# A two-layer backbone block: norm sums in column tiles and chunk by chunk, roots on a quarter of the columns, key projections first

**Profiler page.** One profiled execution on the slowest core, in us unless ns is written; L12 is line 12 of the kernel. 1 busy time (PEld: TensorE's weight loads), 2 busy tenths in 40 slices (PEclk: granted clock), 3 DMA queues, 4 the chain that ended last, 5 costly groups with the idle time before them and its releaser, 6 DMA issues.

```text
span 1597.0 us, 21892 instructions
## 1 busy us (share of the span) xinstructions
PE 1428.5 (89%) x7973; PEld 1192.4 (75%) x7974; DVE 864.8 (54%) x1204; ACT 699.0 (44%) x1084; POOL 171.1 (11%) x145
## 2 busy tenths in 40 slices
PE   6759999988999999999758897779999999999986
PEld 3537778765788878888456666779898988898875
DVE  1456766635333242333535455337778887887443
ACT  3235656523321122121334444237666676676331
POOL 0002222200321312122002221000000000000000
PEclk8889999999999999999878888859999999999997
DMA  9043433452322243222013436218898998989430
GB/s 366 7 158 106 133 115 124 152 165 53 103 82 87 62 131 105 80 76 96 0 53 106 132 106 211 80 45 307 274 325 300 325 322 305 313 306 322 132 121 28
DMA packets 119673, 252.06 MB, mean 158 GB/s; under 512 B 7968, under 2 KB 81952, under 8 KB 118560
## 3 DMA queue, kind: packets, MB, share of 16 engines
q1 hardware_dynamic: 119584, 250.81, 47.2%
HBM read 249.74 MB, written 1.05 MB: 157 GB/s over the span
## 4 chain that ended last, share of the span: by engine, by line
PE 65%; DVE 16%; DMA 8%; ACT 6%; issue 4%; SPq 0%; POOL 0%; DVEq 0%; ACTq 0%; POOLq 0%
PE bank L1560 63%; DMA m_raw<-in_moe 6%; DVE m_lo L1467 4%; ACT m_hi L973 2%; DVE sq L1081 2%; DMA first_w<-in_ada 1%; DVE h_lo L1074 1%; DMA ada_raw<-in_ada 1%; DVE rstd L1058 1%; DVE pl_lo L1165 1%; PE bank L1869 1%; DVE w_lo L1053 1%; PE bank L1678 1%; DVE h_lo L1174 1%; DVE mw_lo L1179 1%
## 5 line engine op out<-in xcount | busy, mean ns | idle before, releaser
L1467 DVE TENSOR_TENSOR m_lo<-m_raw,m_hi 128x1536 fp32r<-128x1536 f32 (+1 forms) x192 | 309.4, 1621 | 101.7 <-ACT m_hi L973 100.2
L973 ACT CAST m_hi<-m_raw 128x1536 fp32r<-128x1536 f32 (+1 forms) x192 | 263.0, 1374 | 146.6 <-DMA m_raw<-in_moe 83.2
L1560 PE MATMUL bank<-h_hi,w_hi 128*128 128x512 f32 (+2 forms) x544 | 215.3, 396 | 47.5 <-DVE h_lo L1074 30.0
L1560 PE MATMUL bank<-h_hi,w_lo 128*128 128x512 f32 (+2 forms) x544 | 213.0, 392 | 0.0
L1560 PE MATMUL bank<-h_lo,w_hi 128*128 128x512 f32 (+2 forms) x544 | 212.3, 390 | 0.0
L1560 PEld LDWEIGHTS bank<-h_hi,w_hi 128*128 128x128 f32 (+1 forms) x544 | 105.0, 193 | 82.5 <-issue 46.3
L1560 PE MATMUL bank<-m_hi,xg_hi 128*128 128x384 f32 (+1 forms) x448 | 149.4, 334 | 8.9 <-issue 4.9
L1560 PE MATMUL bank<-m_lo,xg_hi 128*128 128x384 f32 (+1 forms) x448 | 146.3, 327 | 0.0
L1560 PE MATMUL bank<-m_hi,xg_lo 128*128 128x384 f32 (+1 forms) x448 | 146.3, 327 | 0.0
L1053 DVE TENSOR_TENSOR w_lo<-raw,w_hi 128x2048 fp32r<-128x2048 f32 (+4 forms) x49 | 112.4, 2303 | 59.8 <-ACT w_hi L823 33.4
L1560 PEld LDWEIGHTS bank<-h_lo,w_hi 128*128 128x128 f32 (+1 forms) x544 | 105.4, 194 | 22.5 <-issue 0.2
(11 more groups left out here) (274 smaller groups left out, 2931.7 us busy)
## 6 DMA issues: line engine op xcount, KB each, us to landing
m_raw<-in_moe SPq DMA_DIRECT2D x144, 768.0 KB, 5.9
ada_raw<-in_ada SPq DMA_DIRECT2D x80, 512.0 KB, 4.7
m_raw<-in_moe SPq DMA_DIRECT2D x48, 512.0 KB, 4.4
raw<-in_ffn_w_gate_up SPq DMA_DIRECT2D x44, 512.0 KB, 5.0
first_w<-in_ada SPq DMA_DIRECT2D x8, 1024.0 KB, 15.3
mw_raw<-in_mla SPq DMA_DIRECT2D x8, 640.0 KB, 7.8
raw<-in_ffn_w_down SPq DMA_DIRECT2D x8, 576.0 KB, 4.6
raw<-in_ffn_w_down SPq DMA_DIRECT2D x12, 384.0 KB, 3.6
```

What stands on the lines that cost most here:

```text
L973: act.copy(m_hi[:, slot, 0:size], m_raw[:, slot, 0:size]).then_inc(mo["w_hi"], 1)
L1467: dve.tensor_tensor(m_lo[:, slot, 0:cut], m_raw[:, slot, 0:cut], m_hi[:, slot, 0:cut].bitcast(f32), ALU.subtract).then_inc(mo["w_lo"], 1)
L1560: return pe.matmul(out_, lhs, rhs, start=start, stop=stop, skip_group_check=True)
```

**Timings so far.**

- median of 3 runs: 1602.68 us (1602.36 to 1605.05)
- the profiled execution: 1599.15 us, its span 1597.0 us
- TensorE matmul busy: 1428.5 us (89%)
- VectorE busy: 864.8 us (54%)
- ScalarE busy: 699.0 us (44%)
- granted TensorE clock, mean: 0.935 of full speed
- chain of waits: TensorE 65%, VectorE 16%, DMA 8%, ScalarE 6%

**Task.**

```python
def _rmsnorm(x, g):
    xf = x.astype(jnp.float32)
    y = xf * lax.rsqrt(jnp.mean(xf * xf, axis=-1, keepdims=True) + NORM_EPS)
    return (y * g.astype(jnp.float32)).astype(x.dtype)
...
        h_l = _modulate(_rmsnorm(x, norm_g[i, 0]), mod_l[:, 0], mod_l[:, 1])
        h_c = _modulate(_rmsnorm(ctx, norm_g[i, 0]), mod_c[0], mod_c[1])
...
        # layer 0 (MLA):    q = rmsnorm(h @ w_dq) @ w_uq;  c_kv, k_rope = h @ w_dkv;  k, v = rmsnorm(c_kv) @ w_ukv
        # layer 1 (window): q, k, v = h @ w_qkv;  rotation of q and k;  scores, softmax with sinks
        x = x + mod_l[:, 2] * y_l
...
        h_l = _modulate(_rmsnorm(x, norm_g[i, 1]), mod_l[:, 3], mod_l[:, 4])
        # layer 0: dense SwiGLU over 512 tokens;  layer 1: top-2-of-8 experts over the 256 latent tokens
        x = x + mod_l[:, 5] * out[:n_lat].reshape(b, s, d)
    return _rmsnorm(x, final_norm_g)
```

**Modification.** The sum over partitions is made in four column tiles: tokens 0 to 127 land on partitions 0 to 31 of the bank, tokens 128 to 255 on 32 to 63, and so on (64 tokens each for a latent norm). Root and reciprocal then run on a quarter of the columns, and four matmuls against one broadcast column of the identity write the reciprocals back to all partitions in the bank, from which VectorE reads them (`nc` and `nq` copy them to SBUF). For `n02`, `n11` and `n12` squares and sums follow the residual additions chunk by chunk, through a ring of three. In layer 0 the key and value down-projection comes first, with its low weight parts last; the three `lo_of` calls on VectorE move behind `n01`. The first two weight tiles of the output projection are split before the attention has ended. In layer 1 both key column groups run per chunk, and the value projection and the first queries cover the key rotation.

```diff
-PROJ0_COLS = (256, 128, 288)
+PROJ0_COLS = (288, 256, 128)
...
+            def square(key, kc, dst, src):
+                act.activation(dst, src, ACT.Square).then_inc(norm_sem["sq"], 1)
...
+            def square_x(key, kc):
+                if kc >= RING:
+                    act.wait_ge(*normed(key, "sum", kc - RING + 1))
+                square(key, kc, sq_ring[:, kc % RING, :], x_t[:, kc, :])
...
+            def root(key, chunks, width, nt, bank):
+                act.wait_ge(*normed(key, "sum", chunks))
                 act.wait_ge(s_eps, 1)
-                act.activation(rstd[:, 0:nt], bank[:, 0:nt], ACT.Sqrt, scale=1.0 / width,
+                act.activation(rstd[:, 0:nt // 4], bank[:, 0:nt // 4], ACT.Sqrt, scale=1.0 / width,
                                bias=eps_col[:, 0:1]).then_inc(norm_sem["rms"], 1)
-                if between:
-                    between()
-                if dst_hi is None:
-                    return
+            def widen(key, bank):
+                act.wait_ge(*normed(key, "spread", 1))
+                act.copy(rstd[:, :], bank[:, :]).then_inc(s_wide, 1)
...
             for kc in range(KC):
                 act.wait_ge(s_x[kc // 2], 16)
+                square("n01", kc, sq[:, kc, :], x_t[:, kc, :])
+            root("n01", KC, D, T, B[6])
+            for n in range(ADA_FIRST):
+                ada_first_rows(n)
+                ada_first_cols(n)
+            split(BASE_PROJ0, KC * PROJ0_COLS[0])
+            highs("n01", KC, T, norms_of(0, 0)[1], 0, h_hi, 2)
+            for k in (1, 2):
+                split(BASE_PROJ0 + k, KC * PROJ0_COLS[k])
...
+            act.wait_ge(*normed("n01", "lo", 2 * KC))
+            for kc in range(2):
+                act.wait_ge(s_pj, kc + 1)
+                square("nc", kc, sq[:, 3 + kc, :], B[3 + kc][:, :])
+            act.wait_ge(s_pj, 3)
+            act.copy(kr[NOPE:QKD, :], B[5][0:ROPE, :]).then_inc(s_pje, 1)
+            for part in FIRST_PARTS[0:2]:
+                mla_w_hi(0, part)
+            act.wait_ge(s_pj, 4)
+            square("nq", 0, sq[:, 0, :], B[0][:, :])
+            root("nc", 2, KVL, T, B[6])
+            act.wait_ge(s_pj, 5)
+            square("nq", 1, sq[:, 1, :], B[1][:, :])
+            widen("nc", B[6])
+            highs("nc", 2, T, None, 3, ca_hi, 1)
+            for part in FIRST_PARTS[2:4]:
+                mla_w_hi(0, part)
+            act.wait_ge(s_pj, 6)
+            square("nq", 2, sq[:, 2, :], B[2][:, :])
+            root("nq", 3, QL, T, B[7])
+            widen("nq", B[7])
+            highs("nq", 3, T, None, 0, qa_hi, 1)
...
+                if u == M_UNITS - 2:
+                    act.wait_ge(m["proj"], 4 * PAIRS)
+                    split(BASE_WO0, KC * WO_COLS_0[0])
             mla_o_hi(H - 1)
+            act.wait_ge(m["pv"], H)
+            split(BASE_WO0 + 1, KC * WO_COLS_0[1])
             mla_ada_cols(ADA_MLA - 1)
...
+            def squares_after_wo(layer, base, square_one, mid):
+                for kc in range(KC):
+                    act.wait_ge(wo[layer]["added"], kc + 1)
+                    square_one(kc)
+                    if kc in mid:
+                        split(*mid[kc])
...
+            def squares_after_ffn(m0, m1):
+                for kc in range(m0, m1):
+                    act.wait_ge(ff["added"], ONE + 24 + (kc + 1))
+                    square_x("n11", kc)
...
-                dve.reciprocal(rstd[:, 0:nt], rstd[:, 0:nt]).then_inc(norm_sem["rstd"], 1)
+                dve.reciprocal(rstd[:, 0:nt // 4], rstd[:, 0:nt // 4]).then_inc(norm_sem["rstd"], 1)
...
-                                                 in1=rstd[:, cs], op0=ALU.mult, op1=ALU.mult).then_inc(norm_sem["tmp"], 1)
+                                                 in1=bank[:, cs], op0=ALU.mult, op1=ALU.mult).then_inc(norm_sem["tmp"], 1)
...
-            def norm_sum(key, chunks, nt, bank):
-                for kc in range(chunks):
-                    pe.wait_ge(*normed(key, "sq", kc + 1))
-                    last = mm(bank[:, 0:nt], ones[:, :], sq[:, kc, 0:nt], kc == 0, kc == chunks - 1)
+            def norm_sum(key, kc, chunks, nt, src, bank):
+                w = nt // 4
+                pe.wait_ge(*normed(key, "sq", kc + 1))
+                for j in range(4):
+                    last = mm(bank[32 * j:32 * (j + 1), 0:w], ones[:, 0:32], src[:, j * w:(j + 1) * w],
+                              kc == 0, kc == chunks - 1)
                 last.then_inc(norm_sem["sum"], 1)
+            def norm_spread(key, nt, bank):
+                w = nt // 4
+                pe.wait_ge(*normed(key, "rstd", 1))
+                for j in range(4):
+                    last = mm(bank[:, j * w:(j + 1) * w], ident[:, 32 * j:32 * j + 1].to_broadcast([P, P]),
+                              rstd[:, 0:w], True, True)
+                last.then_inc(norm_sem["spread"], 1)
...
+                if a == 1:
+                    norm_spread("n01", T, B[6])
...
+            KV_TILES = ((3, 0, P), (4, P, 2 * P), (5, 2 * P, 2 * P + ROPE))
+            for kc in range(KC):
+                chunk_wait("n01", kc, 2)
+                for b, c0, c1 in KV_TILES:
+                    mm(B[b][0:c1 - c0, :], wh[:, kc, c0:c1], h_hi[:, kc, :], kc == 0, False)
+                    mm(B[b][0:c1 - c0, :], wh[:, kc, c0:c1], h_lo[:, kc, :], False, False)
+            pe.wait_ge(split_lo, BASE_PROJ0 + 1)
+            for b, c0, c1 in KV_TILES:
+                for kc in range(KC):
+                    last = mm(B[b][0:c1 - c0, :], wl[:, kc, c0:c1], h_hi[:, kc, :], False, kc == KC - 1)
+                last.then_inc(s_pj, 1)
...
+            q_down(1, 0, 0)
+            for kc in range(2):
+                norm_sum("nc", kc, 2, T, sq[:, 3 + kc, :], B[6])
...
+            q_down(1, P, 1)
+            norm_spread("nc", T, B[6])
+            norm_sum("nq", 0, 3, T, sq[:, 0, :], B[7])
+            q_down(2, 0, 2)
+            for kc in (1, 2):
+                norm_sum("nq", kc, 3, T, sq[:, kc, :], B[7])
...
+            chunk_wait("nc", 1, 1)
+            mla_k_proj(0)
+            norm_spread("nq", T, B[7])
+            pe.wait_ge(s_kr, 1)
             mla_q_proj(0, 0)
...
+                        if mc >= 2:
+                            sum_one(mc - 2)
                         mc += 1
-            def ffn(q, e, base, nt):
+                sum_one(KC - 2)
+                sum_one(KC - 1)
...
+            out_proj(0, BASE_WO0, WO_COLS_0, h_hi, h_lo, T, lambda kc: sum_x("n02", kc, B[7]), True)
+            norm_spread("n02", T, B[7])
+            for e in range(2):
+                ffn(ff, e, BASE_FFN0, T, e == 1)
+            for kc in (KC - 2, KC - 1):
+                sum_x("n11", kc, B[7])
...
-            for c2 in range(2):
-                cs = slice(c2 * P, (c2 + 1) * P)
-                for kc in range(KC):
-                    if c2 == 0:
-                        chunk_wait("n11", kc, 2)
+            for kc in range(KC):
+                chunk_wait("n11", kc, 2)
+                for c2 in range(2):
+                    cs = slice(c2 * P, (c2 + 1) * P)
                     last = three(B[c2][:, :], kh[:, kc, cs], kl[:, kc, cs], h_hi[:, kc, :], h_lo[:, kc, :],
                                  kc == 0, kc == KC - 1)
-                last.then_inc(s_kv1, 1)
+                    if kc == KC - 1:
+                        last.then_inc(s_kv1, 1)
...
-            for j in range(2):
-                q_project(0, j, 0, KC)
+            q_project(0, 0, 0, KC)
+            k_rotate()
+            q_project(0, 1, 0, KC)
+            v_project(0, 1)
             q_rotate(0)
+            v_project(1, 4)
+            pe.wait_ge(s_krope1, 3)
+            pe.wait_ge(s_cr, 3)
             pe.wait_ge(s_kdup2, 8)
             g_scores(0)
...
-            out_proj(1, BASE_WO1, WO_COLS_1, o_hi, o_lo, TL)
-            norm_sum("n12", KC, TL, B[6])
+            out_proj(1, BASE_WO1, WO_COLS_1, o_hi, o_lo, TL, lambda kc: sum_lat("n12", kc, B[7]), False)
+            norm_spread("n12", TL, B[7])
...
-            norm_sum("nf", KC, TL, B[6])
+            for kc in range(KC):
+                norm_sum("nf", kc, KC, TL, sq[:, kc, LAT], B[0])
+            norm_spread("nf", TL, B[0])
...
```

More of the change, by code:

```diff
@@ L337, in build @@
         split_lo = sem("split_lo")
-        norm_sem = {s: sem(f"norm_{s}") for s in ("sq", "sum", "rms", "rstd", "tmp", "hi", "lo")}
+        norm_sem = {s: sem(f"norm_{s}") for s in ("sq", "sum", "rms", "rstd", "spread", "tmp", "hi", "lo")}
         norm_base, total = {}, dict.fromkeys(norm_sem, 0)
-        for key, chunks, parts, halves in (("n01", KC, 2, 1), ("nq", 3, 1, 1), ("nc", 2, 1, 1), ("n02", KC, 2, 1),
+        for key, chunks, parts, halves in (("n01", KC, 2, 1), ("nc", 2, 1, 1), ("nq", 3, 1, 1), ("n02", KC, 2, 1),
                                            ("n11", KC, 2, 1), ("n12", KC, 1, 1), ("nf", KC, 1, 0)):
             norm_base[key] = dict(total)
```

(160 more changed lines are left out.)

241 lines of the change are left out of this document (110 added, 131 removed).

**After the run.** Faster: a run takes 3.6% less time than it did.

The changed kernel takes 1545.38 us (median of 4 runs, 1543.0 to 1550.73), the kernel before 1603.87 us (median of 4, 1602.36 to 1607.92). The ratio is 0.9636, with a 95% interval of 0.9602 to 0.967: 58.5 us less. The profiled execution took 1543.42 us, with a span of 1541.2 us.

What follows compares the result with a forecast made beforehand. The prediction put the savings at stage junctions, where TensorE waits for ScalarE and VectorE chains, with the dense FFN unchanged: 24 + 21 + 5 + 16 = 66 us, less 4, is 62 us, so about 1541 us, range 1524 to 1562.

Steps and rivals of the forecast that it cites:

- Start of layer 0: First projections: no weight subtractions ahead of the norm, key and value projection under its chunks, `nc` chain covered; 24 us saved.
- Start of layer 1: Both key groups under the norm's chunks, key rotation, duplication and query rotation under values and queries; 21 us saved together.
- Handover to the output projection of layer 0: Between attention and output projection of layer 0: two weight splits made earlier, 5 us saved.
- The other norms: `n02`, `n11`, `n12`, `nf`: most sums ahead of the last addition, column tiles overlapping; about 4 us each, 16 in all.
- The deduction of 4 us for collisions: In ScalarE's queue: 4 us taken off the summed savings for new collisions of splits and squares.

**Why the prediction held, and where its terms missed.**

The forecast was 1541 us, with a range of 1524 to 1562; measured were 1545.4 us, from 1603.9. The mechanism was right in the main: waiting at the junctions between stages went, and the long stages stayed as they were. The main cause of the gain is the order of work at the start of the two layers: by the profiled executions 21.5 and 27.5 us of 55.8 went from the two stretches that end in each layer's first transposed probabilities. For layer 1 that is shown by putting the old order back, which cost 18.3 us; for layer 0 it is shown in part. That the sum came so near owes something to luck: in the profiled execution the start of layer 0 and the handover gave 12 us less than forecast, and 4.0 us that the experts seem to give and the 4 us taken off for collisions make up for most of it.

**Start of layer 0, forecast 24 us saved.** The forecast said that three weight subtractions no longer stand ahead of the norm, that the key and value projection runs under the norm's chunks, and that the norm chain of the keys and values lies under the query projection. The stretch from the first weight split to the first transposes fell from 83.7 to 62.3 us, 21.5. With the three weight splits alone put back ahead of the norm it took 73.7 us and the kernel 1552.05, 6.7 more; about 4.5 us of that stretch were a lower clock, a granted 0.51 where the changed kernel had 0.82. So by this one execution the splits are a third to a half of this term; the rest, projection under the norm and covered chains, was not taken apart and is argued, not shown. But the forecast left out what comes before: the modulation columns were ready at 41.2 us instead of 36.1. TensorE took each group of 16 modulation matmuls in 1.93 us, where the kernel before took 1.07 while weights were at hand. Net 16.3 us in the profiled execution. With a filler matmul behind each sum of the very first norm, and with full-width sums, the 1.07 us came back and the columns were ready at 35.7 and 35.5 us. But of five kernels that all begin with the short tiled sums, two had the 1.07 us as well and the columns at 35.9 us, so this loss isn't in every execution, and that the short sums bring it is not shown.

**Start of layer 1, forecast 21 us for the order and 4 for the norm.** The forecast said that both key groups fit under the norm's chunks and that key rotation, duplication and query rotation lie under values and queries. The stretch gave 27.5 us (76.5 to 49.0). With the old order alone put back, it took 69.6 us and the kernel 1563.64, 18.3 more: 20.5 us are order, 6.9 the norm's sums and root. The order was sized well; the norm gave 3 us more than its share.

**Handover to the output projection of layer 0, forecast 5 us: the term that was mis-sized.** The stretch went from 211.3 to 210.9 us. The step "two weight splits earlier" left out that the split now stands in ScalarE's stream ahead of work that TensorE needs: ScalarE waited 2.6 us for the weights' transfer (2.0 to 3.1 in six kernels with the early split), split for 1.8 and only then rounded the last probabilities. In those six the stretch took 210.9 to 213.8 us, so none gained more than 0.5. With the two splits put late it took 213.6 us, inside that spread: which placing is better is not settled.

**The other norms, forecast 16 us.** The norm before the FFN (`n02`) gave 3.5, that at the start of layer 1 (`n11`) 6.9, that before the experts (`n12`) 2.5 (from 14.2 to 11.6 us between its last addition and the router) and the final norm 4.2, less 1.2 for the longer FFN that now carries sums: 15.9. The tiles overlap: one chunk's sum takes 0.43 us in a full stretch, 0.89 before. The Trainium skill, page "TensorE: Matmul & The Clock Gate", section "Measured speedup vs the span model", gives 2.38 times for three column tiles of 512 columns; the trace agrees in kind, with 2.1 times for four tiles of 128. With full-width sums and roots the kernel took 1551.8 us, 6.4 more, and with the sums moved behind their phases 1548.94, 3.6 more, of which the stages confirm 2.8 us; neither total lies clear of the spread. The forecast had the gain of the shorter reciprocal given back by a spread and a slower read from PSUM. It is given back, but in part by something else: the spread took 2.09 us (1.17 in two of the other kernels) and the root table's load, hidden under full-width sums before, 1.28 us. The read from PSUM cost nothing: a chunk takes 1.57 us of VectorE, 1.58 before.

**The deduction of 4 us for collisions.** It was meant for splits and squares that collide in ScalarE's queue. The collision that was seen is the one at the handover above; the +5.2 us at the start are another matter. In the profiled execution a transfer of 9.2 us for layer 1's output weights also lay on the chain of waits, and the stretch up to the router gained only 1.0 us where its norm gained 2.5; none of the other six kernels has that transfer on its chain, so it is no cost of the change. Nor are the 4.0 us that the experts seem to gain a gain of it: seven profiled executions of the same expert code took 544.2 to 551.9 us. Since that spread is as large as the smaller terms, those are read from stages, not totals.

**What to carry to other kernels.**

A chain of small operations between two stages can be shortened or covered. Here covering gave more (20.5 us against 6.9 at the start of layer 1): look for matmuls whose inputs are there and put them between the two ends of the chain, as the values here between key projection and key rotation. Before an operation is moved earlier in an engine's stream, ask whether its own input will be there, since everything behind it waits too. When a long step is shortened, look for what was hidden under it: here a table load. And before a difference of 2 us in one stage is believed, look at the same stage in other kernels that leave it alone: here it varied by 3 us.

**What the runs showed of the hardware.**

The same group of 16 modulation matmuls took 1.07 or 1.93 us. In the kernel before, the granted clock reads 1.00 (2.4 GHz) from 18 to 24 us, where a group took 1.07, and 0.50 (1.2 GHz) from 25 to 36 us, where it took 1.93. After 9.4 us of unbroken full-width sums, and after 13.1 us of tiled sums with a filler, the groups came down to 1.07 us. After tiled sums alone, with gaps of 0.2 to 1.1 us between them, three kernels kept 1.93 us for over 20 us, and two came down to 1.07. What decided between them the runs don't show: the kernel with the fewest gaps was among the three. Nor does the granted clock help there, since the window of this stretch in the changed kernel reads 1.00:

```profile
13.00:41.00 28.00, 24.78 (x168) 14.52 (x168) 0.95 (x1) 3.83 (x17) 0.00 (x0) 1.00 1.05 391
```

The lengths contradict it; the length of the same matmuls at two places is the safer reading.

A float32 matmul with 128 output partitions and 512 columns costs 0.89 us; as four column tiles of 32 partitions and 128 columns, with eight weight loads in 0.16 us, it costs 0.43. A `scalar_tensor_tensor` that reads the reciprocals from PSUM is as fast as one that reads them from SBUF (a chunk of four operations 1.57 and 1.58 us). A reciprocal costs VectorE 3.36 us on 512 columns, 1.76 on 256, 0.95 on 128 and 0.55 on 64, so taking it before the spread and not behind saves 2.4 us of it, against which the spread itself and the uncovered table load have to be counted.
